# Attention of a two-layer encoder step, re-cut from single heads to pairs of heads

## The chip, the cores and the metric

The kernel runs on one core of a Trainium2 chip. A core has a matrix engine (TensorE, PE in the profile; its weight loads are listed as PEld), VectorE (DVE), ScalarE (ACT), GpSimd (POOL), and SyncE (SP), which issues transfers. The engines run their own instruction streams in order and meet at semaphores. The metric is the time of one execution on the device in microseconds (us), the median of several runs.

## The reference

One inference step of a hybrid encoder for two request groups: 1024 prompt frames and 64 sample frames, model width 1024, two layers. Layer 0 (even) has two parallel groups of eight heads of width 64: A, sparse attention in which an indexer scores keys and each query keeps the 256 best (144 for the sample), and B, band attention over nine chunks of 64 frames with a learned bias. Layer 1 (odd) has 16 heads of sliding-window attention C with two key-value heads and a learned sink. Each layer ends in a SwiGLU network. What the attention stages compute, cut to its core:

```
rel    = relu(einsum('btnd,bsd->btns', iq, ik))           # indexer, layer 0, A
score  = where(admissible, einsum('btns,btn->bts', rel, iw), -inf)
sel    = top_k(score, 256)                                # keys each query keeps
logits = einsum('btkgd,btskd->btkgs', q, k[sel]) * 64 ** -0.5
out_A  = einsum('btkgs,btskd->btkgd', softmax(logits), v[sel])
logits = einsum('bctkgd,bcskd->bckgts', q, k) * 64 ** -0.5 + bias   # B (C: no bias, a sink)
out    = einsum('bckgts,bcskd->bctkgd', softmax(where(valid, logits, -inf)), v)
h      = h + concatenate([out_A, out_B]) @ w_out
h      = h + (silu(g) * u) @ w_ffn_out                    # g, u = split(rmsnorm(h) @ w_ffn_in)
```

All data are float32. The large projections split both operands into two rounded parts and add three products; the attention products run in plain float32, for which the trace shows two MATMUL records for each product (and one for each transpose).

## The kernel before

The 1088 frames are nine tiles of 128 (tile 0 holds the 64 sample frames). The program runs even projections (0 to 434 us), even attention (to 892), output projection and feed-forward network, then the same for the odd layer (odd attention from 1948 to 2163).

Attention is a list of jobs, one for each kind and tile. `EVEN_JOBS` has 18: A1 to A8, A0, B0 to B8, in a mixed order. `ODD_JOBS` has C0 to C8. A job attends with its 128 queries to `blocks` of 128 keys: t blocks for A of tile t, up to 5 for B and for tile 0, at most 2 for C. `width` is the number of key columns. A job is cut into steps. In the even layer a step is one head (8 steps a job, 144 in all), in the odd layer four heads (36 in all). `Plan` (L142) writes out what each engine does around step n; the loops of the engines all run over n:

- TensorE (`pe_attention`, L925): logits of step n, one matmul for each head and key block with the query half (64 partitions) as stationary operand (L967), into `s_banks[n % 2]`; transposes of q and k of the next job through bank 7 (L949); transposes of the probabilities of step n - 2, in groups of four blocks through banks 4 and 5 (L980); values of step n - 3 (L996), with the transposed probabilities stationary and all 128 columns of a value pair moving, of which half is used; transposes of finished outputs (L949).
- VectorE (`dve_attention`): `mask_logits(n)` adds mask or bias and finds the row maximum (L1824 in the even layer, L1798 to L1807 in the odd), then in the even layer some items of the top-k search, a bisection over the bits of the threshold (`topk_item`, L1658 and its neighbours). `spread_over_steps` (L219) deals these items to the steps by an estimated free time. Then the inverse of the row sums (L1785) and the low part of a finished output (L1836).
- ScalarE (`act_attention`): copies one head's result out of bank 6 (L1275), copies out of bank 7 (L1241 to L1259), transposed probabilities into SBUF (L1286), exponentials with row sums (L1305, L1299).
- GpSimd (`pool_attention`): multiplies eight heads' results by the inverse row sums (L1509).

So an output goes: values, copy of each head, multiplication on GpSimd, transposes, high part on ScalarE, low part on VectorE. A product waits in TensorE's queue for what its predecessors need, in the written order: the logits of step n wait for the masks of step n - 2. Semaphores carry names such as `qk_mm` (logits done), `logit` (masked), `prob` (exponentials), `pt_mm` and `pt_out` (transposed, copied), `pv_mm` (values).

## Time and profile before

| what | us |
|---|---|
| median of 3 runs | 3089.8 (3089.21 to 3094.53) |
| span of the profiled execution | 3078.3 |
| TensorE busy in it | 2938.4 |
| VectorE busy | 1300.4 |
| ScalarE busy | 954.8 |
| GpSimd busy | 837.9 |
| even attention, from the first transpose to the output projection | 434 to 892 |
| odd attention | 1948 to 2163 |

The span runs from the first to the last instruction; the median of the timed runs is 11.5 us longer, which is what lies around it (the profiled execution's own time is not listed apart from its span). A matmul's busy time is modelled past the next one's start, so a busy TensorE may still have room; the time between the starts of two instructions is the surer measure. Idle time of an engine that nothing waits for costs nothing.

### The profile page before, as it was taken

The page shows a single profiled execution, that of the slowest core. Times are in us where ns is not written, and L with a number is a line of the kernel's source. Part 1 is how long each engine was busy: PE and PEld are TensorE (multiplying, and loading weights), DVE is VectorE, ACT ScalarE, POOL GpSimd, SP SyncE. Part 2 cuts the span into 40 slices and gives each one's busy share as a digit, 9 for nine tenths or more (in the row PEclk, how much of TensorE's full clock was granted, in tenths as well). Part 3 has the DMA queues.
Part 4 walks back from the last instruction along what each step waited for, and adds up shares of the span by engine and source line. Part 5 has one row for each costly group of instructions (what it writes and reads, how often), then busy time and mean ns, then how long its engine had stood idle before and what let it go on. Part 6 is the DMA issues. An engine that isn't in the chain of part 4 may idle for free. (4 is left out here: it accounts for less than half of the span.)

```text
span 3078.3 us, 46663 instructions
## 1 busy us (share of the span) xinstructions
PE 2938.4 (95%) x17655; PEld 2739.9 (89%) x17655; DVE 1300.4 (42%) x2804; ACT 954.8 (31%) x2297; POOL 837.9 (27%) x886
## 2 busy tenths in 40 slices
PE   4999999999999999999999989899999999999999
PEld 4766678889999899999999978799999999999998
DVE  6448986766424222222222255465241222222223
ACT  3355415555542211112111151377232111111110
POOL 7577710000022211112221067201222212211110
PEclk8999987899999999999999989899999999999999
DMA  4211240010120111111111023100101111111111
GB/s 137 64 44 54 76 152 25 27 36 27 34 85 28 42 42 41 41 41 41 54 55 41 14 60 102 61 28 9 42 28 56 55 42 42 52 46 42 42 42 59
DMA packets 90945, 154.54 MB, mean 50 GB/s; under 512 B 12240, under 2 KB 27472, under 8 KB 90640
## 3 DMA queue, kind: packets, MB, share of 16 engines
q1 hardware_dynamic: 72832, 128.74, 13.6%
q10 hardware_dynamic: 17936, 23.35, 2.2%
q8 instruction: 122, 2.00, 0.3%
q14 instruction: 55, 0.45, 0.0%
HBM read 127.13 MB, written 24.92 MB: 49 GB/s over the span
## 5 line engine op out<-in xcount | busy, mean ns | idle before, releaser
L797 PE MATMUL s_banks<-act_hi,ring_hi 128*128 128x352 f32 (+1 forms) x2496 | 825.3, 331 | 15.9 <-POOL ring_lo L1497 8.1
L799 PE MATMUL s_banks<-act_hi,ring_lo 128*128 128x352 f32 (+1 forms) x2496 | 818.4, 328 | 0.0
L798 PE MATMUL s_banks<-act_lo,ring_hi 128*128 128x352 f32 (+1 forms) x2496 | 817.9, 328 | 0.0
L1497 POOL TENSOR_TENSOR ring_lo<-raw,ring_hi 128x512 fp32r<-128x512 f32 x264 | 335.2, 1301 | 1223.0 <-ACT ring_hi L1327 1221.5
L797 PEld LDWEIGHTS s_banks<-act_hi,ring_hi 128*128 128x128 f32 x2496 | 471.4, 189 | 25.8 <-POOL ring_lo L1497 15.0
L798 PEld LDWEIGHTS s_banks<-act_lo,ring_hi 128*128 128x128 f32 x2496 | 473.3, 190 | 1.0 <-issue 0.3
L799 PEld LDWEIGHTS s_banks<-act_hi,ring_lo 128*128 128x128 f32 x2496 | 471.3, 189 | 0.0
L1886 DVE TENSOR_TENSOR silu_out<-silu_out,s_banks 128x384 f32<-128x384 f32 x132 | 70.2, 532 | 857.1 <-ACT silu_out L1341 857.0
L1897 DVE TENSOR_TENSOR xT<-xT,bank 128x352 f32<-128x352 f32 (+1 forms) x480 | 253.2, 532 | 191.9 <-PE bank L799 191.9
L797 PE MATMUL bank<-hT_hi,ring_hi 128*128 128x352 f32 (+1 forms) x960 | 313.6, 327 | 0.0
L799 PE MATMUL bank<-hT_hi,ring_lo 128*128 128x352 f32 (+1 forms) x960 | 313.6, 327 | 0.0
L1341 ACT ACTIVATE silu_out<-s_banks 128x384 f32<-128x384 f32 x132 | 62.7, 475 | 789.9 <-PE s_banks L799 789.8
L879 PE MATMUL s_banks<-ring_hi,act_hi 128*128 128x512 f32 (+2 forms) x648 | 250.8, 387 | 23.9 <-POOL ring_lo L555 16.8
L1327 ACT ACTIVATE ring_hi<-raw 128x512 fp32r<-128x512 f32 x264 | 152.4, 623 | 378.8 <-PE bank L799 272.8
L880 PE MATMUL s_banks<-ring_hi,act_lo 128*128 128x512 f32 (+2 forms) x648 | 244.7, 378 | 0.0
L881 PE MATMUL s_banks<-ring_lo,act_hi 128*128 128x512 f32 (+2 forms) x648 | 244.3, 377 | 0.0
L1509 POOL TENSOR_TENSOR o_tok<-o_tok,row_inv 128x512 f32<-128x512 f32 x36 | 38.1, 1057 | 614.5 <-DVE row_inv L1785 614.5
L1658 DVE TENSOR_SCALAR_CACHE_REDUCE count_flags<-score,candidate 128x1024 bf16<-128x1024 f32 (+4 forms) x217 | 198.5, 923 | 3.4
L879 PEld LDWEIGHTS s_banks<-ring_hi,act_hi 128*128 128x128 f32 x648 | 126.4, 195 | 62.8 <-issue 25.9
L797 PEld LDWEIGHTS bank<-hT_hi,ring_hi 128*128 128x128 f32 x960 | 180.3, 188 | 0.0
L799 PEld LDWEIGHTS bank<-hT_hi,ring_lo 128*128 128x128 f32 x960 | 180.2, 188 | 0.0
L1286 ACT ACTIVATE PT<-bank 128x512 f32<-128x512 f32 (+3 forms) x292 | 131.3, 490 | 146.0 <-PE bank L980 145.5
(161 smaller groups left out, 4403.4 us busy)
## 6 DMA issues: line engine op xcount, KB each, us to landing
raw<-in_w_up SPq DMA_DIRECT2D x176, 256.0 KB, 2.9
raw<-in_w_down SPq DMA_DIRECT2D x88, 256.0 KB, 3.5
raw<-in_w_even SPq DMA_DIRECT2D x40, 256.0 KB, 2.7
raw<-in_w_out SPq DMA_DIRECT2D x32, 256.0 KB, 2.9
scratch_cq<-p_out ACTq DMA_DIRECT2D x18, 256.0 KB, 2.0
q_tok<-scratch_cq SPq DMA_DIRECT2D x9, 512.0 KB, 3.4
xT<-in_xT SPq DMA_DIRECT2D x8, 544.0 KB, 5.2
out_yT<-xT SPq DMA_DIRECT2D x8, 544.0 KB, 2.7
```

Of the source, the lines that this page charges most:

```text
L797: pe.matmul(out, w_hi, x_hi, start=first, stop=False)
L798: pe.matmul(out, w_hi, x_lo, start=False, stop=False)
L799: return pe.matmul(out, w_lo, x_hi, start=False, stop=last)
L879: pe.matmul(out, act_hi[:, k, c0:c1], ring_hi[:, sl, 0:width], start=(k == 0), stop=False)
L880: pe.matmul(out, act_lo[:, k, c0:c1], ring_hi[:, sl, 0:width], start=False, stop=False)
L881: mm = pe.matmul(out, act_hi[:, k, c0:c1], ring_lo[:, sl, 0:width], start=False, stop=(k == KT - 1))
L1286: act.activation(b_["PT"][:, m % 2, 512 * x:512 * x + w], bank(4 + no % 2)[:, 0:w], ACT.Copy).then_inc(s.pt_out, 1)
L1327: act.activation(ring_hi[:, sl + k, :], raw[:, k % 4, :], ACT.Copy).then_inc(hi_done, 1)
L1497: pool.tensor_tensor(ring_lo[:, sl + k, :], raw[:, k % 4, :], ring_hi[:, sl + k, :].bitcast(F32), ALU.subtract).then_inc(lo_done, 1)
L1658: ins = dve.tensor_scalar(count_flags[phase][:, tiles.index(t) % 2, 0:w], sc, bound[:, c:c + 1], None, op, ALU.add, accum_out=at_least[:, ...
L1886: dve.tensor_tensor(s_, s_, bank(2 * (q % 2) + 1)[:, 0:w], ALU.mult).then_inc(h_made, 1)
L1897: dve.tensor_tensor(x, x, ps[:, 0:w], ALU.add).then_inc(dn_add, 1)
```

## The change

A step of the even layer is now a pair of heads (72 steps), whose queries and keys lie in the two partition halves. The odd layer keeps steps of four heads, taken as two pairs. Logits alternate between the halves, head x of the pair goes to `s_banks[x]`, and one matmul covers up to four adjacent key blocks (512 columns). In the value products the value half (64 columns) is stationary and the transposed probabilities move; the two heads of a pair write the lower and upper 64 partitions of one place in bank 6, which so holds the output already transposed, four pairs to a bank. ScalarE copies a whole bank at once (`copy_out`), GpSimd spreads the inverse row sums to 64 columns for each head, TensorE transposes that instead of the output, VectorE multiplies (`scale_out`), then come high and low part as before. Even lags are one step (transposes) and two (values) instead of two and three. The rows of the output weights are reordered on the host to fit.

```diff
-        self.group = 4 if kind == "C" else 1
+        self.group = 4 if kind == "C" else 2
         self.steps = self.heads // self.group
+        self.og_steps = 2 if kind == "C" else 4
...
-TR_LAG, PV_LAG, OUT_LAG = 2, 3, 4
...
+            elif j + 1 < len(jobs):
+                self.early[f + 2] += [("q", j + 1, 0)]
+                self.early[f + 3] += [("k", j + 1, 0)]
+            for i in range(job.steps // job.og_steps):
+                self.late[f + (i + 1) * job.og_steps - 1 + pv_lag] += [("o", j, i)]
+        self.groups = [(j, i) for j, job in enumerate(jobs) for i in range(job.steps // job.og_steps)]
...
-EVEN_PLAN, ODD_PLAN = Plan(EVEN_JOBS), Plan(ODD_JOBS)
+EVEN_PLAN, ODD_PLAN = Plan(EVEN_JOBS, 1, 2), Plan(ODD_JOBS, 2, 3)
...
-        free.append(max(530 * len(job.blocks), 2000) - 1.1 * job.width - 250)
+        free.append(max(680 * len(job.blocks), 2500) - 2.2 * job.width - 500)
...
+        def key_runs(job):
+            runs = []
+            for b, blk in enumerate(job.blocks):
+                rows = SAMPLE if job.t == 0 and b == len(job.blocks) - 1 else P
+                joins = b % 4 and (job.kind != "B" or band_block(blk) == band_block(job.blocks[b - 1]) + 1)
+                if joins:
+                    runs[-1][2] += rows
+                else:
+                    runs.append([b, P * b, rows])
+            return runs
...
+                return v_a[0:rows, blk, 64 * half:64 * half + 64], rows
...
+        def pairs_of(job, i):
+            if job.kind == "C":
+                return [(2 * i + m, 2 * (i % 2) + m, (m, 2 + m)) for m in range(2)]
+            return [(i, i, (0, 1))]
+        def logits_of(job, n, x):
+            if job.kind == "C":
+                return s_banks[n % 2][:, 256 * x:256 * x + 256]
+            return s_banks[x]
...
-                    pe.wait_ge(s.o_made, plan.count("o", use))
-                    src, cols = b_["o_tok"][j % 2][:, :], range(512 * i, 512 * i + 512, P)
+                    pe.wait_ge(s.inv_wide, plan.count("o", use))
+                    src, cols = b_["inv"][:, :, :].rearrange("p h d -> p (h d)"), range(0, 512, P)
...
-                if n >= 2:
-                    pe.wait_ge(s.logit, n - 1)
-                for x, head in enumerate(step_heads(job, i)):
-                    pair, half = q_pair(job, head)
-                    q = b_["qT"][64 * half:64 * half + 64, j % 2, P * pair:P * pair + P]
-                    for b in range(len(job.blocks)):
-                        kT, _, rows = key_ops(layer, job, head, b)
-                        c = stride_of(job) * x + P * b
-                        mm = pe.matmul(s_banks[n % 2][:, c:c + rows], q, kT, start=True, stop=True)
+                if job.kind == "C":
+                    if n >= 2:
+                        pe.wait_ge(s.logit, n - 1)
+                elif n:
+                    pe.wait_ge(s.logit, 2 * n)
+                for pair, _, heads_ in pairs_of(job, i):
+                    for b, c, width in key_runs(job):
+                        for half in range(2):
+                            q = b_["qT"][64 * half:64 * half + 64, j % 2, P * pair:P * pair + P]
+                            out = logits_of(job, n, heads_[half])[:, c:c + width]
+                            mm = pe.matmul(out, q, keys_of(job, pair, half, b, width), start=True, stop=True)
...
+                    if job.kind == "C":
+                        pe.wait_ge(s.prob, n + 1)
+                    else:
+                        pe.wait_ge(s.prob, 2 * n + 1 + group[-1][0])
                     if no >= 2:
                         pe.wait_ge(s.pt_out, no - 1)
-                    for m, (g, b) in enumerate(group):
-                        c = stride_of(job) * g + P * b
-                        mm = pe.transpose(bank(4 + no % 2)[:, P * m:P * m + P], b_["L"][n % 3][:, c:c + P], ident[:])
+                    for m, (h, b) in enumerate(group):
+                        mm = pe.transpose(bank(4 + no % 2)[:, P * m:P * m + P], probs_of(job, n, h, b), ident[:])
...
-                if n:
-                    pe.wait_ge(s.o_copy, n)
+                if i % job.og_steps == 0 and g:
+                    pe.wait_ge(s.o_copy, g)
                 nb = len(job.blocks)
-                for x, head in enumerate(step_heads(job, i)):
+                for pair, place, heads_ in pairs_of(job, i):
                     for b in range(nb):
-                        _, v, rows = key_ops(layer, job, head, b)
-                        c = P * (x * nb + b)
-                        mm = pe.matmul(bank(6)[:, P * x:P * x + P], b_["PT"][0:rows, n % 2, c:c + P], v,
-                                       start=(b == 0), stop=(b == nb - 1))
+                        for half in range(2):
+                            v, rows = values_of(job, pair, half, b)
+                            c = pt_at(job, n, heads_[half] * nb + b)
+                            mm = pe.matmul(bank(6)[64 * half:64 * half + 64, P * place:P * place + P], v,
+                                           b_["PT"][0:rows, c:c + P], start=(b == 0), stop=(b == nb - 1))
...
-            for n in range(n_steps + OUT_LAG + 1):
+            for n in range(n_steps + plan.tail):
                 if n < n_steps:
                     logits(n)
+                if 0 <= n - plan.pv_lag < n_steps:
+                    times_values(n - plan.pv_lag)
                 for use in plan.early[n]:
                     transposes(use)
-                if 0 <= n - TR_LAG < n_steps:
-                    transpose_probs(n - TR_LAG)
-                if 0 <= n - PV_LAG < n_steps:
-                    times_values(n - PV_LAG)
+                if 0 <= n - plan.tr_lag < n_steps:
+                    transpose_probs(n - plan.tr_lag)
...
+            def copy_out(g):
+                act.wait_ge(s.pv_mm, plan.last_step(g) + 1)
+                if g:
+                    act.wait_ge(s.o_lo, g)
+                act.activation(b_["y"][:, :], bank(6), ACT.Copy).then_inc(s.o_copy, 1)
...
+                act.wait_ge(s.o_scaled, g + 1)
+                src = b_["y"][:, :].rearrange("p (a b) -> p a b", a=4)[:, :, 0:c1 - c0]
+                act.activation(act_hi[:, k0:k0 + 4, c0:c1], src, ACT.Copy).then_inc(s.o_hi, 1)
...
+                for x in range(2):
+                    act.wait_ge(s.logit, 2 * n + x + 1)
+                    L = b_["L"][(2 * n + x) % 3][:, 0:w]
+                    act.activation(L, L, ACT.Exp, bias=neg_max[:, n % 6, x:x + 1], scale=-1.0,
+                                   accum_out=row_sum[:, j % 2, 2 * i + x:2 * i + x + 1]).then_inc(s.prob, 1)
...
-                out = b_["o_tok"][j % 2][:, 512 * i:512 * i + 512].rearrange("p (h d) -> p h d", h=8)
+            for g, (j, i) in enumerate(plan.groups):
+                pool.wait_ge(s.inv, (2 if plan.jobs[j].kind == "C" else 1) * (g + 1))
+                if g:
+                    pool.wait_ge(s.tr_mm, plan.use_no[("o",) + plan.groups[g - 1]] + 1)
                 inv = row_inv[:].rearrange("p (h o) -> p h o", o=1).to_broadcast([P, 8, HD])
-                pool.tensor_tensor(out, out, inv, ALU.mult).then_inc(s.o_made, 1)
+                pool.tensor_copy(b_["inv"][:, :, :], inv).then_inc(s.inv_wide, 1)
...
+                dve.wait_ge(s.prob, e + 1 if job.kind == "C" else 2 * e + 2)
...
+            def scale_out(g):
+                dve.wait_ge(s.o_copy, g + 1)
+                dve.wait_ge(s.tr_mm, plan.use_no[("o",) + plan.groups[g]] + 1)
+                y = b_["y"][:, :]
+                dve.tensor_tensor(y, y, bank(7), ALU.mult).then_inc(s.o_scaled, 1)
...
-                dve.tensor_tensor_reduce(b_["L"][n % 3][:, 0:w], s_banks[n % 2][:, 0:w], add, -HD ** -0.5, 3e38,
-                                         ALU.add, ALU.min, neg_max[:, n % 6, 0:1]).then_inc(s.logit, 1)
...
+                    m = 2 * n + x
+                    if m >= 3:
+                        dve.wait_ge(s.pt_mm, plan.probs_moved((m - 3) // 2, (m - 3) % 2))
+                    dve.tensor_tensor_reduce(b_["L"][m % 3][:, 0:w], s_banks[x][:, 0:w], add, -HD ** -0.5, 3e38,
+                                             ALU.add, ALU.min, neg_max[:, n % 6, x:x + 1]).then_inc(s.logit, 1)
...
+                if n + 1 in plan.late:
+                    for use in plan.late[n + 1]:
+                        invert_sums(plan.group_no[use[1:]])
+                for use in plan.late[n]:
+                    scale_out(plan.group_no[use[1:]])
                 if layer == 0 and n < n_steps:
-                    items = list(range(ITEMS_BY_STEP[n - 1] if n else ITEMS_BY_UNIT[-1], ITEMS_BY_STEP[n]))
-                for k in items:
-                    topk_item(dve, k, 1)
-                for use in plan.late[n]:
-                    out_lo(use)
+                    for k in range(ITEMS_BY_STEP[n - 1] if n else ITEMS_BY_UNIT[-1], ITEMS_BY_STEP[n]):
+                        topk_item(dve, k, 1)
...
-    d["w_out0"] = by_rows(np.asarray(i["w_out_even"])[0])
-    d["w_out1"] = by_rows(np.asarray(i["w_out_odd"])[0])
+    out_rows = np.concatenate([cols(0, pair_a), np.arange(512, 1024)])
+    d["w_out0"] = by_rows(np.asarray(i["w_out_even"])[0][out_rows])
+    d["w_out1"] = by_rows(np.asarray(i["w_out_odd"])[0][cols(0, pair_c)])
```

On TensorE, one head of job A5 (five blocks of keys) in the kernel before: five logit matmuls, five transposes of probabilities two heads back, five value matmuls three heads back. Numbers behind the tile names are buffers.

```order
L967 MATMUL s_banks<-kT_a,qT_124 128x128 [waits logit0]
L967 MATMUL s_banks<-kT_a,qT_124 128x128 x4
L980 MATMUL bank<-ident,L_1_130 128x128 [waits pt_out0,prob0]
L980 MATMUL bank<-ident,L_1_130 128x128 x3
L980 MATMUL bank<-ident,L_1_130 128x128 [waits pt_out0]
L996 MATMUL bank<-v_a,PT_132 128x128 [waits o_copy0,pt_out0]
L996 MATMUL bank<-v_a,PT_132 128x128 x4
```

The second step of job A5 in the changed kernel (two heads; values and transposes are of job B3, three blocks):

```order
L1005 MATMUL s_banks<-kT_a,qT_124 128x512 [waits logit0]
L1005 MATMUL s_banks<-kT_a,qT_124 128x512
L1005 MATMUL s_banks<-kT_a,qT_124 128x128 x2
L1038 MATMUL bank<-PT_132,v_b 64x128 [waits pt_out0]
L1038 MATMUL bank<-PT_132,v_b 64x128 x5
L1020 MATMUL bank<-ident,L_0_129 128x128 [waits pt_out0,prob0]
L1020 MATMUL bank<-ident,L_0_129 128x128 x3
L1020 MATMUL bank<-ident,L_0_129 128x128 [waits pt_out0,prob0]
L1020 MATMUL bank<-ident,L_1_130 128x128 x3
L1020 MATMUL bank<-ident,L_1_130 128x128 [waits pt_out0,prob0]
L1020 MATMUL bank<-ident,L_1_130 128x128
```

Four logit matmuls stand for two heads where ten stood. The values come ahead of the transposes now, of the step before last; the transposes are of the step just before, each group waits for its own head's exponentials, and the next logits wait for the masks of the step just issued.

On VectorE, in job A5 of the kernel before (ISA is the masking operation and the reading of its maximum):

```order
L1824 ISA L_2_131,neg_max<-s_banks,score 128x640 [waits pt_mm0,qk_mm0]
L1824 ISA neg_max 128x1
L1666 TENSOR_SCALAR enough<-at_least 128x2 [waits topk_step]
L1661 SCALAR_TENSOR_TENSOR candidate<-kth,enough 128x2 [waits topk_step]
L1658 TENSOR_SCALAR count_flags_118,at_least<-score,candidate 128x896 [waits topk_step]
L1785 RECIPROCAL row_inv<-row_sum 128x8 [waits o_made0,o_copy0]
L1824 ISA L_0_129,neg_max<-s_banks,score 128x640 [waits pt_mm0,qk_mm0]
L1824 ISA neg_max 128x1
L1669 TENSOR_TENSOR kth<-kth,enough 128x2 [waits topk_step]
L1658 TENSOR_SCALAR count_flags_118,at_least<-score,candidate 128x1024 [waits topk_step]
L1836 TENSOR_TENSOR act_lo<-bank,act_hi 128x4x128 [waits o_hi0]
```

And in the changed kernel, from the second step of A5:

```order
L1887 ISA L_2_131,neg_max<-s_banks,score 128x640 [waits pt_mm0,qk_mm0]
L1887 ISA neg_max 128x1
L1887 ISA L_0_129,neg_max<-s_banks,score 128x640 [waits pt_mm0]
L1887 ISA neg_max 128x1
L1844 TENSOR_TENSOR y_127<-y_127,bank 128x512 [waits tr_mm0,o_copy0]
L1713 SCALAR_TENSOR_TENSOR candidate<-kth,enough 128x2 [waits topk_step]
L1710 TENSOR_SCALAR count_flags_118,at_least<-score,candidate 128x896 [waits topk_step]
L1721 TENSOR_TENSOR kth<-kth,enough 128x2 [waits topk_step]
L1710 TENSOR_SCALAR count_flags_118,at_least<-score,candidate 128x1024 [waits topk_step]
L1887 ISA L_1_130,neg_max<-s_banks,score 128x640 [waits pt_mm0,qk_mm0]
L1887 ISA neg_max 128x1
```

Two masks stand together, and the second waits for `pt_mm`, the transposes of the first head of the step before. Behind them `scale_out` waits for the copy of the bank and for the transposed inverse, ahead of the step's top-k items.

## Rows read from the trace of the kernel before

**Rows 1.** The page: busy time of each engine, then tenths in 40 slices.
```profile
PE 2938.4 (95%) x17655; PEld 2739.9 (89%) x17655; DVE 1300.4 (42%) x2804; ACT 954.8 (31%) x2297; POOL 837.9 (27%) x886
...
PE   4999999999999999999999989899999999999999
DVE  6448986766424222222222255465241222222223
PEclk8999987899999999999999989899999999999999
```

**Rows 2.** Windows: length, busy of PE, PEld, DVE, ACT, POOL, clock, DMA share, GB/s.
```profile
434.00:892.00 458.00, 440.25 (x3230) 396.63 (x3231) 278.56 (x731) 246.49 (x717) 24.64 (x23) 0.92 0.13 43
1952.00:2165.00 213.00, 201.27 (x1516) 184.04 (x1517) 109.87 (x198) 144.62 (x481) 25.65 (x24) 0.93 0.09 28
2010.00:2140.00 130.00, 129.54 (x1074) 121.16 (x1074) 80.57 (x137) 97.82 (x328) 12.54 (x12) 1.00 0.07 21
```

**Rows 3.** Timeline, PE, one head of job A5: start, length, line, operation, count.
```profile
645.71 0.77 PE L980 MATMUL bank<-ident,L 128*128 128x128 f32 x5
646.31 1.28 PE L996 MATMUL bank<-v_a,PT 128*128 128x128 f32 x10
647.52 1.38 PE L967 MATMUL s_banks<-kT_a,qT 64*128 64x128 f32 x10
648.83 0.44 PE L980 MATMUL bank<-ident,L 128*128 128x128 f32 x2
```

**Rows 4.** Timeline, PE: two score pieces of one half, then of both halves.
```profile
292.50 1.77 PE L859 MATMUL bank<-ikT,iqT 64*128 64x448 f32 x4
...
300.82 1.02 PE L859 MATMUL bank<-ikT,iqT 64*128 64x448 f32 x4
```

**Rows 5.** VectorE by line in even attention: count, busy, mean ns, idle before.
```profile
L1658 DVE TENSOR_SCALAR_CACHE_REDUCE count_flags<-score,candidate 128x896 bf16<-128x896 f32 (+1 forms) x102 | 112.7, 1105 | 1.6
L1824 DVE CUSTOM_DVE_ANT_0 L<-s_banks,score 128x384 f32<-128x384 f32 (+6 forms) x56 | 48.8, 872 | 78.4 <-PE s_banks L967 78.3
L1824 DVE CUSTOM_DVE_ANT_0 L<-s_banks,bias 128x640 f32<-128x640 f32 (+5 forms) x72 | 48.0, 667 | 43.0 <-PE s_banks L967 42.7
L1836 DVE TENSOR_TENSOR act_lo<-bank,act_hi 128x512 fp32r<-128x512 f32 (+1 forms) x18 | 11.9, 660 | 20.7 <-ACT act_hi L1241 20.7
L1813 DVE SCALAR_TENSOR_TENSOR bias<-bias,band_mask 128x640 f32<-128x640 f32 x8 | 6.5, 818 | 2.6 <-PE s_banks L967 2.6
```

**Rows 6.** VectorE by shape in even attention: masks of three widths, a 512-wide two-input operation.
```profile
L1824 DVE CUSTOM_DVE_ANT_0 L<-s_banks,score 128x1024 f32<-128x1024 f32 x8 | 9.8, 1225 | 22.5 <-PE s_banks L967 22.5
L1824 DVE CUSTOM_DVE_ANT_0 L<-s_banks,score 128x896 f32<-128x896 f32 x8 | 8.7, 1092 | 18.9 <-PE s_banks L967 18.9
L1824 DVE CUSTOM_DVE_ANT_0 L<-s_banks,score 128x640 f32<-128x640 f32 x8 | 6.6, 825 | 6.2 <-PE s_banks L967 6.2
L1836 DVE TENSOR_TENSOR act_lo<-bank,act_hi 128x512 fp32r<-128x512 f32 x16 | 11.0, 690 | 19.5 <-ACT act_hi L1241 19.5
```

**Rows 7.** ScalarE by line in even attention: the copy of one head's result.
```profile
L1275 ACT ACTIVATE o_tok<-bank 128x64 f32<-128x64 f32 x144 | 31.5, 219 | 6.8 <-PE bank L996 6.7
```

**Rows 8.** Timeline, VectorE: first and last operation of one masking chain in odd attention.
```profile
2065.00 1.22 DVE L1798 TENSOR_TENSOR L<-s_banks,c_mask 128x1024 f32<-128x1024 f32 x1 [0.66 <-PE s_banks L967]
...
2067.70 0.16 DVE L1807 TENSOR_TENSOR raw_max<-neg_max,neg_sinks 128x4 f32<-128x4 f32 x1
```

**Rows 9.** Windows of 10 us in even attention, columns as in rows 2.
```profile
440.00:450.00 10.00, 7.23 (x24) 5.04 (x23) 8.41 (x39) 4.04 (x18) 1.14 (x1) 0.50 0.80 281
490.00:500.00 10.00, 10.00 (x65) 8.83 (x65) 6.43 (x22) 5.74 (x19) 0.00 (x0) 0.82 0.26 80
550.00:560.00 10.00, 8.13 (x53) 6.12 (x52) 9.12 (x18) 5.71 (x25) 1.04 (x1) 1.00 0.22 80
560.00:570.00 10.00, 9.14 (x40) 7.90 (x39) 6.72 (x18) 4.12 (x16) 0.00 (x0) 0.59 0.00 1
600.00:610.00 10.00, 9.03 (x64) 7.39 (x63) 8.05 (x24) 5.99 (x24) 0.69 (x1) 1.00 0.00 0
```

248 lines of the change are left out of this document (121 added, 127 removed).

## The prediction

> **What bounds the kernel now.** The page comes first. TensorE is busy 95% of the span, VectorE 42%, and in the slices of the two attention stages TensorE is still full [rows 1]. The windows of the stages then show how much the others have to do there: in the 458 us of even attention VectorE is busy 279 and ScalarE 246, in the 213 us of odd attention 110 and 145 [rows 2]. The list by line says whom VectorE waits for: ahead of its masks it sits idle over 120 us, for the logits of TensorE [rows 5]. So TensorE's order of matmuls sets both stages, and the other engines have room, VectorE 180 us of it in the even layer.
>
> The timeline of one head gives the prices. In A5 (five blocks) ten value records take 1.21 us from the first start to the next group's, ten logit records 1.31, five transposes 0.60 [rows 3]: a record of 128 columns costs 0.112, a transpose 0.11, the group of logits 0.2 more and the others up to 0.1. A block costs a head 0.22 + 0.11 + 0.22 us.
>
> **The change part by part.** *Logits.* The half that a head does not use lies idle now. Score pieces in the projection stage show what two halves do: two pieces in one half (four records of 448 columns) take 1.77 us, two in opposite halves 1.02 [rows 4], so the second runs beside the first. The logits of a pair therefore cost what one head's cost: 0.22 us a block (moving columns stay, only repeated weight loads go) + 0.2.
>
> *Values.* Two records of 128 columns a head and block as before, but with 64 stationary columns, and the two heads in opposite column halves. No row shows column halves. Bounds: one after the other, 0.45 us a block and pair; side by side, 0.22. I take 0.22, as the nearest row is that of the row halves [rows 4], and keep the other as a rival. The Trainium skill, "TensorE: Matmul & The Clock Gate", part 3 on packing, gives 2.38 for three column tiles; at that efficiency (0.79, an estimate from the page) values would cost 0.28 and the time below would rise by about 8 us.
>
> *Transposes* of probabilities stay, 0.22 a block and pair. The inverse sums are transposed in place of the outputs, four and four. With q and k this is 0.4 us a step (9 to 12 transposes a job of four steps). A pair step of n blocks so costs TensorE 0.66n + 0.8 us where two heads cost 1.12n + 1: with 304 blocks of pairs in 72 steps, 259 us in place of about 410. The order puts the values ahead of the transposes, so a step passes three shapes of matmul where it passed two; from values to logits the starts lie 0.20 apart where 0.11 is the rule, from transposes to values there is no gap [rows 3], and I have charged 0.1 for the new one, 11 us of TensorE over 108 steps, most of it beside VectorE's work. The Trainium skill, "TensorEngine Tiling (Array Packing)", key properties, says that a change of tiling mode, not of tile, drains the array, which speaks against three shapes in a step. By it the 0.1 is due each time; if the new change were as free as the one from transposes to values, the sum would be about 3 us less. The 0.09 above agrees with the rule, no row shows column tiles.
>
> *VectorE becomes the bound of the even layer.* Its work doesn't shrink: 279 us [rows 2] plus 18 multiplications of 512 columns (0.69 each, the price of another two-input operation of that size that reads a bank [rows 6]), 12 us: 291. Of this A7 and A8, which have no top-k items left, hold 8 x 1.225 + 8 x 1.092 + 3 = 22 [rows 6]; to the end of B8 it is 269. (A mask costs 0.16 us + 1.04 ns a column, from the widths in rows 6. All 144 take some 102; with 12 for low parts, 7 for biases [rows 5] and 4 for inverses that leaves about 155 for the items, 2.4 for each of 64 steps.) Two things are added. Once a job `scale_out` stands behind the masks and waits until ScalarE, after the last transposed probabilities, has copied the bank: transposes of the second head 0.6, their copy 0.5, the bank's copy 0.6, while a mask takes 0.8 [rows 6], so 0.8 us x 16 = 13; the items are queued behind it. And a second mask waits for the transposes of the first head of the step before, which TensorE issues only after logits and values; at five blocks this loop (1.3 + 1.2 + 0.9 + 0.2 + mask 0.8 + 0.2 = 4.6) is just under VectorE's step (masks 1.65, 2.4 of items, group work 0.6 = 4.7), so it decides only where items are few: 6 us. In sum 288. In A7 and A8 the loop sets the step: 1.74 + 1.64 + 1.1 + 1.09 + 0.2 = 5.8 and 1.96 + 1.86 + 1.1 + 1.23 + 0.2 = 6.4, four each, 49. Head and tail of the stage (first q, last mask to the last low part): 12, an estimate from the same durations. Together 349 at the full clock.
>
> *Clock.* TensorE fell to 1.2 GHz as the stage began, behind a pause, and was granted 2.4 GHz again only between 490 and 500; it fell once more after B1, when 550 to 560 held 53 matmuls, and stayed up at 600 to 610 with 64 [rows 9]. With VectorE as bound TensorE idles in the short jobs, so I expect 1.2 GHz from the start into B0, and from B1 and B2 on into the job behind. There a step costs 1.3n + 1.6 where that exceeds VectorE's: A3 5.6 against 4.1, A4 6.9 against 4.4, half of B0, which also makes the biases (1.6 a step [rows 5]), 8.2 against 6.2, half of A0 8.2 against 4.5, B3 5.6 against 4.1: 6 + 10 + 4 + 8 + 6 = 34 us. Bounds: 0 and, with the whole stage at 1.2 GHz, 180 (below). Even attention 383, less 458: -75.
>
> *ScalarE* gives up 144 copies of one head's result (31.5 us [rows 7]) for 18 of a bank; at some 230 us of 383 it stays covered. *GpSimd* spreads instead of multiplying, once a job, ahead of need. SP's queue is passed by nothing; the loads of a job wait for values of an older job, and the shortest lead, that of B6, is one step: at most 1 to 2 us.
>
> *Odd layer.* A steady step is 1074 / 44.25 = 24.3 in 130 us, 5.35 each; ScalarE is busy 4.03 of it [rows 2]. After: TensorE two pairs of two blocks, logits 1.1, values 1.0, transposes 1.0, others 0.5 = 3.6. VectorE 2.86 for the chain of a step [rows 8] and half of (0.69 + 0.69 + 0.4) = 3.75. ScalarE as before, 4.0: it swaps two copies of part of a bank for one of the whole. So ScalarE is next; with three engines so close I add 0.35 for waits among them, the ends being 0 and the full 1.35: 4.35. Over 32 full steps 1.0 x 32, less 2 at the ends: -30.
>
> The rest of the program (projections, feed-forward network, 2400 us) is not touched. Sum: -105 against the profiled execution's 3078.3, and the same against 3089.8, whose 11.5 us lie outside the span: 2985 us.
>
> **Rivals.** *The column halves run one after the other* (for: no row shows them; against: the row halves). Values cost 0.22 more a block and pair: five-block steps take 5.7 us by the loop, the even stage 46 more, of which 14 comes back since a fuller TensorE keeps its clock; odd steps 4.5 on TensorE, 13 us in all: 3030.
>
> *The clock costs nothing* beyond what the kernel before lost too, VectorE alone decides: 2951.
>
> *The clock stays low, and the kernel is slower.* TensorE, waiting for VectorE in every step, is held at 1.2 GHz through the even stage. Every step then costs 1.3n + 1.6 or VectorE's longer time: 2 x 259 plus 10 for the short jobs, plus 12: 540, 82 more than before, less 30 in the odd layer: 3142. It decides from 139 us of clock loss on (458 + 30 - 349). Against it: at 1.2 GHz these jobs fill TensorE, and it was granted 2.4 GHz again from such stretches [rows 9].
>
> *Nothing runs side by side*, logits included: 1.1n + 0.8 a step on TensorE and the loops serial on top, about the old time, 3090. Against it: rows 4.
>
> **How the numbers follow.** Forecast 48% (2985, its own range 2960 to 3015), column halves in turn 20%, no clock loss 17%, low clock 8%, nothing beside 7%. The range 2940 to 3055 takes the first three with their spread and leaves out 15%. A change under 0.2%, 6 us, could not be told from none. Faster: 48 + 20 + 17 and a third of the last, 87%; same 4%; slower 8% and the rest of the last, 9%.
>
> **What would show it.** Logit records of the two halves starting a few ns apart, and value records likewise: two of 128 columns within 0.12 us. A five-block value group of a pair 1.2 us long; 2.3 would mean halves in turn. VectorE near full to the end of B8 and TensorE waiting for `logit` there, the reverse of now; `scale_out` waiting about 0.8 us for the bank's copy. Granted clock half in A1 to A4, B1 and B2. An odd step of 4.35 us with ScalarE over 90% busy. Wrong would be: VectorE under 80% busy in the first 64 steps of the even stage, or a clock at half in the long jobs.

## The result and the profile after

| | before | changed |
|---|---|---|
| median of the timed runs, us | 3089.5 (3087.1 to 3094.5, 4 runs) | 2939.7 (2930.0 to 2942.2, 4 runs) |
| ratio to before, with its interval | | 0.9511 [0.9497, 0.9525] |
| profiled span, us | 3078.3 | 2939.5 |
| up to the even attention | 434.5 | 440.5 |
| even attention | 457.2 | 366.4 |
| even output, feed-forward, odd projection | 1056.6 | 1056.1 |
| odd attention | 214.5 | 151.9 |
| odd output and feed-forward | 911.4 | 920.7 |

An attention stage is counted from the first transpose of queries to the first matmul of the output projection. The kernel is 150 us faster where 105 was forecast; 2939.7 lies just outside the range (2940 to 3055). The two attentions gave 153 us. The stages that the change does not touch are 15 us longer in this profile. Against that, the profiled execution of before was a quick one. Runs of both kernels list about 2 us between their time and their span (2941.4 and 2939.5 here), so the 3078.3 us of before stand for about 3080, 9 us under its median; of the 11.5 us that were taken to lie around the span, most are this. The profiled execution of the changed kernel was 2 us over its median, and together the three nearly cancel.

The page of the changed kernel, against [rows 1]:

```profile
PE 2728.8 (93%) x16695; PEld 2469.9 (84%) x16695; DVE 1316.4 (45%) x2840; ACT 932.4 (32%) x2105; POOL 826.9 (28%) x886
...
PE   4899997788899999999999989799999999999998
...
DVE  6438998888433122222222265684412222222223
ACT  3345505566722211111111151595221111111110
PEclk8999997899999999999999999999999999999999
```

In slices 7 to 11, the even attention, TensorE is no longer full; VectorE stands at 8 in the first four of them and at 4 in the last, where A7 and A8 have no top-k items left. Windows of the stages (length, busy of PE, PEld, DVE, ACT, POOL, clock, DMA share, GB/s): even attention, odd attention, A1 to the end of B8, the middle of the odd layer. They answer to [rows 2].

```profile
440.50:806.80 366.30, 295.12 (x2525) 208.53 (x2525) 284.89 (x748) 229.70 (x542) 17.01 (x23) 0.90 0.16 52
1862.90:2014.80 151.90, 132.82 (x1258) 100.04 (x1258) 120.69 (x223) 138.99 (x462) 21.21 (x23) 0.96 0.13 41
447.50:749.40 301.90, 243.76 (x2035) 172.02 (x2037) 261.56 (x704) 186.86 (x459) 10.10 (x15) 0.88 0.14 45
1920.00:1981.00 61.00, 58.99 (x578) 45.33 (x579) 54.57 (x97) 60.99 (x204) 7.74 (x8) 1.00 0.11 34
```

VectorE is busy 87% of A1 to B8; in the middle of the odd layer ScalarE has next to no idle time (60.99 of 61 us). TensorE in the timeline, one step of A5 with two heads, against one head in [rows 3]:

```profile
612.17 1.35 PE L1005 MATMUL s_banks<-kT_a,qT 64*128 64x512 f32 x8
613.45 1.31 PE L1038 MATMUL bank<-PT,v_a 128*64 128x128 f32 x20
614.69 0.66 PE L985 MATMUL bank<-ident,q_tok 128*128 128x128 f32 x4
615.19 1.04 PE L1020 MATMUL bank<-ident,L 128*128 128x128 f32 x8
617.13 0.41 PE L1020 MATMUL bank<-ident,L 128*128 128x128 f32 x2 [0.91 <-ACT PT L1345]
```

From start to start the logits of two heads take 1.28 us and their values 1.24, what one head took before. The records of the two halves start 6 to 7 ns apart, in the logits and in the values. What VectorE waits for from A1 to the end of B8 (waiter, what ended the wait, us, times, longest):

```profile
DVE L L1887 <- PE bank L1020: 20.3, 25, 2.6
DVE y L1844 <- ACT y L1300: 11.2, 14, 1.0
DVE L L1887 <- PE s_banks L1005: 0.8, 3, 0.4
```

Before, the masks waited for logits [rows 5]; now they wait for transposes (a free `L` buffer), and `scale_out` for ScalarE's copy of the bank, 0.8 us each time as forecast.

### The profile page after: what moved, and what is told of

Its sections match the earlier page's. It is cut to its first block and busy times, and to the rows that moved or that the text cites. A ratio compares the mean times of both kernels' runs of the same rounds, so it can differ in the third digit from the quotient of the medians.

```text
span 2939.5 us, 44414 instructions
## 1 busy us (share of the span) xinstructions
PE 2728.8 (93%) x16695; PEld 2469.9 (84%) x16695; DVE 1316.4 (45%) x2840; ACT 932.4 (32%) x2105; POOL 826.9 (28%) x886
## 5 line engine op out<-in xcount | busy, mean ns | idle before, releaser
L895 PE MATMUL s_banks<-ring_hi,act_hi 128*128 128x512 f32 (+2 forms) x648 | 251.5, 388 | 24.7 <-POOL ring_lo L571 16.6
L1561 POOL COPY inv<-row_inv 128x512 f32<-128x512 f32 x36 | 28.0, 779 | 463.2 <-DVE row_inv L1837 463.2
L814 PE MATMUL bank<-hT_lo,ring_hi 128*128 128x352 f32 (+1 forms) x480 | 156.8, 327 | 0.0
```

Of the source, the lines that this page charges most:

```text
L814: pe.matmul(out, w_hi, x_lo, start=False, stop=False)
L895: pe.matmul(out, act_hi[:, k, c0:c1], ring_hi[:, sl, 0:width], start=(k == 0), stop=False)
```

## The experiments

All start from the changed kernel. "Even", "odd" and "last" are stages of the profile as above ("last": odd output and feed-forward, untouched by every edit); the ratio is to the kernel before.

| run | median us | ratio, interval | even | odd | last |
|---|---|---|---|---|---|
| changed | 2939.7 | 0.9511 [0.9497, 0.9525] | 366.4 | 151.9 | 920.7 |
| e1 values in turn | 2979.1 | 0.9641 [0.9612, 0.9671] | 398.7 | 157.9 | 918.7 |
| e2 logits in turn | 2965.4 | 0.9592 [0.9551, 0.9632] | 397.4 | 154.5 | 907.2 |
| e3 logits by block | 2936.0 | 0.9496 [0.9465, 0.9526] | 369.3 | 153.7 | 910.1 |
| e4 thin items | 2895.8 | 0.9370 [0.9340, 0.9401] | 323.3 | 152.0 | 916.7 |
| e5 fill | 2949.3 | 0.9535 [0.9510, 0.9561] | 376.3 | 151.9 | 909.0 |
| e6 scale behind items | 2936.3 | 0.9504 [0.9481, 0.9527] | 364.2 | 151.9 | 920.2 |
| e7 odd high part on GpSimd | 2940.0 | 0.9511 [0.9486, 0.9536] | 364.6 | 151.0 | 921.7 |
| e8 transposes first | 2992.5 | 0.9671 [0.9641, 0.9702] | 413.3 | 152.0 | 918.1 |
| e9 odd low part on GpSimd | 2953.9 | 0.9548 [0.9521, 0.9574] | 365.7 | 161.8 | 925.8 |
| e10 odd both parts | 2939.8 | 0.9522 [0.9498, 0.9545] | 367.2 | 150.1 | 920.7 |
| e11 less fill | 2925.6 | 0.9466 [0.9444, 0.9488] | 365.4 | 151.9 | 908.8 |
| e12 e10 and e11 | 2926.8 | 0.9464 [0.9444, 0.9483] | 366.4 | 150.1 | 910.7 |
| e13 changed again | 2935.2 | 0.9503 [0.9478, 0.9529] | 367.0 | 152.5 | 923.6 |
| e14 fill in four jobs | 2934.5 | 0.9505 [0.9484, 0.9526] | 365.3 | 152.0 | 911.8 |
| e15 less fill again | 2926.5 | 0.9474 [0.9453, 0.9494] | 367.0 | 151.9 | 908.8 |

The last column scatters over 19 us from kernel to kernel though nothing in it is edited. Where the edit does not touch the stage, the even column lies between 364.6 and 367.2 (changed, e7, e9, e10, e13), the odd one between 151.9 and 152.5. So an experiment is read in its stage, not in its total, and an even attention within 3 us of another is not told from it.

**Do the halves run side by side? (e1, e2, e3)**

```diff
# e1
-                    for b in range(nb):
-                        for half in range(2):
+                    for half in range(2):
+                        for b in range(nb):
# e3: joins = False in key_runs; e2: that, and half outside of the key runs
```

> The changed kernel, with the value products of a pair in another order: all blocks of the first head, then all blocks of the second, instead of the heads alternating block by block. The same matmuls and the same result. Theory (two column halves run beside each other only where neighbouring matmuls lie in opposite halves): the value group of a five-block pair goes from 1.24 us to about 2.3, the step of the odd layer from 3.84 us to about 4.5 (TensorE 3.6 + 0.9), the odd attention from 152 us to about 172 and the even one from 366 to 395-415; in all 2980 to 3020 us against 2940. Rival (the order does not matter, the gain of the values lies in the 64 stationary columns themselves): within 6 us of 2940, and the group stays at 1.24 us.

> The changed kernel with one logit matmul for each block of 128 keys, all of the lower partition half, then all of the upper one. The same result. Theory (row halves run beside each other only as neighbours): 0.11 us more a block and pair, so the logit group of five blocks goes from 0.8-1.3 us to about 1.3 and more, the odd step from 3.84 to about 4.05 (TensorE becomes its bound), the even steps of four and more blocks gain up to 0.5 us each where the wait of the second mask sets them: 2952 to 2975 us. Rival (order does not matter): within 6 us of 2940.

> The changed kernel with one logit matmul for each block of 128 keys and the halves alternating block by block, so that the joining of blocks to matmuls of up to 512 columns is taken away alone. The same result. Theory (the moving columns cost, the joining saves only repeated weight loads that run under the matmuls): 2934 to 2947 us, no change that can be told. Rival (each of the added weight loads, 0.19 us long, is in the way): 10 us or more slower, and the group of five blocks longer by over 0.3 us.

TensorE in a five-block step, of e1, e2 and e3 in this order:

```profile
617.05 2.02 PE L1038 MATMUL bank<-PT,v_a 128*64 128x128 f32 x20
619.00 0.66 PE L985 MATMUL bank<-ident,q_tok 128*128 128x128 f32 x4
```
```profile
618.69 2.16 PE L1005 MATMUL s_banks<-kT_a,qT 64*128 64x128 f32 x20
620.78 1.31 PE L1038 MATMUL bank<-PT,v_a 128*64 128x128 f32 x20
```
```profile
611.01 1.39 PE L1005 MATMUL s_banks<-kT_a,qT 64*128 64x128 f32 x20
612.32 1.31 PE L1038 MATMUL bank<-PT,v_a 128*64 128x128 f32 x20
```

In turn, one head's records behind the other's, the same twenty records take 1.95 us (values) and 2.09 us (logits) instead of 1.24 and, in e3, 1.31; the even attention grows by 32 us in e1, and in e2 by 28 over e3. Joining blocks alone (e3) is worth 0.03 us a group: right as expected. In e2 the whole fell into its range (2965 us), but not by its parts: the group grew by 0.8 us, 0.16 a block where 0.11 was expected, and the odd step stayed at 3.83 us where 4.05 was. Two things in e1 were not as expected: values in turn cost 0.7 us a group and not 1.1, and the steady odd step stayed (3.82 us against 3.81). Both have one reason, read from the spacing of the records: the second head's first record starts at 617.76, the first head's last at 618.08, so that three or four records of each run still lie side by side. With two blocks a head, in the odd layer, nearly all do: its value group grows from 1.02 to 1.08 us. So e1 did not load TensorE in the steady odd steps and says nothing of its slack there. The 6 us by which the odd attention grew in e1 lie in its first eight steps (32.0 us against 26.4), in the four value groups of job C0 (2.89 us each against 1.47).

**What bounds the even layer? (e4, e6, e8)**

```diff
# e4, in topk_item, and a threshold of 16 for the count in this stage
-                c, w = TOPK_TILES.index(t), score_width(t)
+                c, w = TOPK_TILES.index(t), (64 if phase else score_width(t))
# e6: the loop over scale_out(...) stands behind the loop over topk_item(...)
# e8: even layer, transpose_probs(n, lo, hi)
                     logits(n)
+                transpose_probs(n - plan.tr_lag, 0, 2)
                 times_values(n - plan.pv_lag)
...
-                transpose_probs(n - plan.tr_lag)
+                transpose_probs(n - plan.tr_lag, 2)
```

> The changed kernel with the top-k items of the even attention stage working on 64 columns of the scores instead of 512 to 1024: all instructions and their waits stay, but the selection is made from 64 columns, so this part of the computation is left out. It takes about 115 us from VectorE between the first mask of job A1 and the end of B8. Theory (VectorE bounds that stretch, 262 us busy of 302): it falls to about 247 us, where the loop of the second mask (18.7 us a job of five blocks) and, in short jobs, VectorE's fixed work are next; the whole at 2870 to 2905 us. Rival (TensorE, its clock and the waits among the engines set the stretch, VectorE is only busy beside them): less than 20 us gained, 2920 us or more.

The window from the first mask of A1 to the end of B8 in e4:

```profile
445.10:703.90 258.80, 224.72 (x2035) 158.79 (x2037) 162.48 (x704) 185.06 (x459) 9.33 (x15) 0.97 0.17 55
```

VectorE has 99 us less to do (162 for 262), the stretch is 43 us shorter (259 for 302): less than the theory's 55, more than the rival's 20. Split by the first mask of each job, A1 to B3 fall from 158 to 124 us, A5 to B8 only from 144 to 135, half of it in A6. In the long jobs B5, B6, B7 and B8, with next to no items, a job still takes 19.5 to 20.1 us. So VectorE sets the short jobs. Part of their 34 us can be the clock's, since half clock (explained below) from A1 on fell with it, from 72 us to 17; what that is worth is put at about 11 us below. In the long jobs (A5 to B8) the masks wait 38.1 us for transposes in e4 where they waited 11.0. That points at the loop mask, exponential, transposes, next mask as what sets them; it is read from these waits, and no run made the loop shorter.

> The changed kernel with VectorE's multiplication of a finished bank (scale_out) put behind the top-k items of its step instead of ahead of them. Theory (VectorE bounds the even layer to the end of B8, so its 11 us of waiting for the bank's copy are on the path, and the items can cover them): 8 to 12 us faster, 2928 to 2934 us, the wait in that place under 0.2 us each. Rival (the wait only goes elsewhere: the later multiplication makes the masks or the low part wait): within 4 us of 2940.

VectorE's waits over the same stretch in e6:

```profile
DVE L L1887 <- PE bank L1020: 30.5, 40, 1.5
DVE bias L1874 <- PE s_banks L1005: 0.3, 1, 0.3
```

The 11.2 us of `scale_out` are gone from the list, and the masks' wait for transposes has grown from 20.3 to 30.5; the even attention is 2 us shorter, no more than its scatter. The rival held: this wait had stood beside the loop, not on top of it.

> The changed kernel with the first two groups of transposed probabilities of the step before put ahead of the values of the step before last on TensorE, in the even layer alone. The second mask of a step waits for these transposes. Theory (this loop costs VectorE the 20 us that its masks wait for transposes up to the end of B8, and sets A7 and A8): these waits fall below 8 us, A7 and A8 from 46.6 us to about 42, the whole 12 to 20 us faster, 2920 to 2928. Rival (the transposes now wait on TensorE for the exponentials, with the values queued behind them, and the loop is as long as before or longer): no gain, up to 20 us slower.

TensorE's waits in the even attention, of the changed kernel and of e8:

```profile
PE s_banks L1005 <- DVE neg_max L1887: 44.1, 41, 2.9
PE bank L1020 <- ACT PT L1345: 18.7, 39, 0.9
```
```profile
PE bank L1022 <- ACT PT L1350: 45.1, 40, 1.8
PE bank L1022 <- ACT L L1337: 26.7, 53, 1.8
PE s_banks L1005 <- DVE neg_max L1892: 23.0, 18, 2.5
```

The rival held, and beyond its bound: 47 us more in the even attention. In the order of the change the values fill TensorE while ScalarE makes the exponentials; with the transposes ahead, TensorE stands 27 us waiting for exponentials, and 45 for copies in place of 19. VectorE's masks do wait less for transposes (17 us in the whole stage against 33), but `scale_out` now waits 41 us for the copy of the bank, up from 19.

**What bounds the odd layer? (e7, e9, e10)**

```diff
# e7: out_hi of the odd layer leaves ScalarE; in pool_attention, behind the spreading of inv
+                    pool.wait_ge(s.o_scaled, g + 1)
+                    pool.tensor_copy(act_hi[:, 4 * i:4 * i + 4, c0:c1], src).then_inc(s.o_hi, 1)
# e9: out_lo leaves VectorE; e10: both
+                    pool.wait_ge(s.o_hi, g + 1)
+                    pool.tensor_tensor(act_lo[...], src, act_hi[...], ALU.subtract).then_inc(s.o_lo, 1)
```

> The changed kernel with the copy of the scaled output to the high part of the odd layer (18 of 512 columns) made by GpSimd, which idles there, instead of by ScalarE. Theory (ScalarE alone sets the steady odd step, 3.84 us, and TensorE and VectorE have slack): the step goes to about 3.58 us, the odd attention from 152 us to 143-145, the whole to 2929-2934 us. Rival (three engines are equally full, the next one holds the step above 3.75): 3 us or less.

> The changed kernel with the low part of the scaled output (18 subtractions of 512 columns) of the odd layer made by GpSimd instead of VectorE. In the steady odd layer two steps take 7.7 us; ScalarE's instructions follow each other there without a gap and add up to 7.65 us by the distances of their starts, VectorE's to 7.2 and 0.5 of waiting for ScalarE's copy of the bank. Theory (both are at the end of their room, and either alone gives nothing back): two steps stay at 7.6 to 7.7 us, the odd attention at 150 to 153, the whole within 4 us of 2940. Rival (VectorE alone sets the step, which the run without the high part on ScalarE would also allow): two steps at 7.1 to 7.2, the odd attention 143 to 145, 8 us faster.

> The changed kernel with the high part (from ScalarE) and the low part (from VectorE) of the scaled output of the odd layer both made by GpSimd. Theory (ScalarE and VectorE together set the odd step): two steps go from 7.7 us to 7.1-7.2, the odd attention from 152 us to 142-145, the whole 6 to 10 us faster, 2930 to 2934. Rival (TensorE, or a wait that neither sum shows, is next at once): two steps above 7.5 us, less than 4 us gained.

The distance of the masks, over 24 steady steps, is 3.81 us in the changed kernel, 3.72 in e7, 3.72 in e10; in e9 it is 4.12. Windows of 61 us in the middle of the stage, e7 and e10:

```profile
1916.00:1977.00 61.00, 59.73 (x600) 46.51 (x598) 56.22 (x101) 59.11 (x202) 13.32 (x17) 1.00 0.11 34
```
```profile
1916.00:1977.00 61.00, 59.72 (x598) 46.46 (x596) 51.85 (x93) 59.08 (x200) 20.55 (x25) 1.00 0.11 34
```

ScalarE was the bound, by a hair: with 0.26 us a step taken from it the step falls by 0.09, and ScalarE is no longer full (59.1 of 61 us). What is then taken from VectorE as well (56.2 to 51.9 us busy) changes nothing. That TensorE is next there is read from its busy time, 98% (3.65 us a step by that; 3.6 in the forecast); no run took work from it in these steps. The theories of e7 and e10 left TensorE out. Both rivals held in the gain (0.9 and 1.8 us in the odd attention), though the step of 3.72 us lies just under their bounds of 3.75 and half of 7.5. e9 came out slower, as neither its theory nor its rival expected. The trace shows a reason, GpSimd and VectorE in e9:

```profile
1944.20 1.27 POOL L1569 TENSOR_TENSOR act_lo<-y,act_hi 128x512 fp32r<-128x512 f32 x1 [5.48 <-ACT act_hi L1311]
```
```profile
1944.68 0.80 DVE L1872 SCALAR_TENSOR_TENSOR neg_max<-raw_max,neg_sinks 128x4 f32<-128x4 f32 x1
1945.52 0.16 DVE L1875 TENSOR_TENSOR raw_max<-neg_max,neg_sinks 128x4 f32<-128x4 f32 x1
```

An operation of VectorE on four columns, 0.16 us elsewhere, lasts until GpSimd's subtraction ends (1945.47), and ScalarE's exponentials wait for it. The Trainium skill, "SBUF — State Buffer", Who interferes with whom, says that a VectorE instruction with two inputs from SBUF contends with a GpSimd instruction that reads SBUF, and calls this contention an exclusive lock; the trace agrees. In the steady steps one such small operation in every two steps is stretched, by 0.64 or 0.96 us, 0.40 a step on average; the step grew by 0.31. In e10 the same subtraction fell beside VectorE's mask and maximum, and the small operations kept their 0.16.

**What is the half clock worth? (e5, e11 to e15)**

"Half clock" is time in which the granted clock of TensorE is 0.5, 1.2 GHz in place of 2.4. The "fill" is idle matmuls that keep TensorE at work while it waits.

```diff
+                    fills = {"A1": 14, "A2": 11, "A3": 6, "B1": 18, "B2": 11, "B3": 6}
+                    for _ in range(fills.get(job.kind + str(job.t), 0) if i or j < 4 else 0):
+                        pe.matmul(s_banks[_ % 2][:, 512:640], ident[:], ident[:], start=True, stop=True)
                     pe.wait_ge(s.logit, 2 * n)
# e11, e15: A1 4, A2 4, A3 5, B1 6, B2 4, B3 5; e14: without B1 and B2; e12: e11 and e10
```

> The changed kernel with 6 to 18 idle matmuls of 128 columns a step in the short jobs A1, A2, A3, B1, B2 and B3 of the even layer, written to a part of the logit banks that nothing reads, ahead of the wait for the masks, so that TensorE keeps working where it waits for VectorE. Theory (VectorE sets these jobs, and the 72 us of half clock cost it little): half clock falls to under 40 us, the even attention from 366 us to 354-366, the whole 2926 to 2940 us. Rival (the clock still costs the 34 us that the forecast gave it): the even attention falls below 340 us, the whole below 2915. Third way (the added matmuls are in the way of the logits): slower by up to 20 us.

A3, from its first mask to that of A4, in the changed kernel and in e5:

```profile
477.20:493.00 15.80, 12.54 (x77) 7.88 (x79) 12.95 (x44) 9.88 (x27) 0.61 (x1) 0.74 0.10 35
```
```profile
478.80:492.70 13.90, 13.27 (x114) 9.79 (x114) 12.73 (x45) 9.67 (x27) 0.61 (x1) 1.00 0.10 30
```

At the full clock A3 is 1.9 us shorter. In all, half clock in the even attention fell from 75 to 21 us, and yet it grew by 10 us: in A1, A2, B1 and B2 the fill was in the way (2.1, 2.3, 7.5 and 3.6 us). So the third way held. Taking for each of A2, A3, B0, B1, A0, B3, A6 and B8 the run in which it had least half clock (for B1 the least without a fill in it), the changed kernel loses 11.5 us to it, of which no run got back all. This is an estimate: the best of several runs for each job, and B1 and A0 still had 6.3 and 3.4 us of half clock there.

> The changed kernel with 4 to 6 idle matmuls of 128 columns a step in the jobs A1 to A3 and B1 to B3, a third of those tried before, which had kept the clock up but were in the way in A1, A2, B1 and B2. Theory (the half clock costs the even layer some 8 us in all, as the jobs without it showed: A3 13.9 us against 15.8, B3 14.1 against 16.1, A6 24.3 against 25.9): half clock falls from 72 us to 20-45, the even attention from 366 to 358-365, the whole 0 to 8 us faster. Rival (the clock costs the 34 us of the forecast): more than 20 us faster.

> The last two together: both parts of the odd layer's output on GpSimd, and 4 to 6 idle matmuls a step in the short even jobs. The effects lie in different stages and should add: 2924 to 2936 us, faster than the changed kernel by 4 to 16 us. Rival (neither is worth anything beyond the scatter of a run): within 4 us of 2940.

> The changed kernel itself, beside the next two on the same chip. Theory (the 14 us are scatter of untouched stages): its median lies anywhere from 2926 to 2942, within 6 us of the kernel with the fill in the same call. Rival (the fill is worth 14 us): 2936 to 2942, at least 9 us above the fill.

> Idle matmuls in A1, A2, A3 and B3 alone (4, 4, 5 and 5 a step), none in B1 and B2, where they had made the jobs 2.3 and 0.9 us longer. By the jobs without half clock (A2 1.1, A3 1.9, B3 2.4 us less) the even attention falls from 366 to 359-363 us, the whole 3 to 7 us below the changed kernel of the same call. Rival (the clock falls elsewhere instead, as in B1 and B4 with the other fill): even attention 364 to 368, no gain.

> The kernel with 4 to 6 idle matmuls a step in A1 to A3 and B1 to B3 once more. Theory (scatter): even attention 364 to 367 us, the whole within 6 us of the changed kernel in the same call. Rival (worth 14 us in the whole): 2920 to 2930 us, at least 9 below it.

With less fill the half clock is 41 to 51 us, and the even attention 365 to 367: nothing gained that can be told from scatter. A2, A3 and B3 are 5.4 us shorter together, but B1 and B2, with the fill in them, are 2.3 and 0.9 longer, and the clock fell in B4 instead (1.6 us longer). Even so e11, e12 and e15 are the fastest kernels that compute everything, 9 to 14 us below the changed one. In their profiles the difference lies in the last stage (909 to 911 us against 921 and 924), where TensorE waits less for the low part of the weights, which GpSimd makes; of e13 and e15:

```profile
PE s_banks L813 <- POOL ring_lo L1550: 16.3, 10, 3.5
```
```profile
PE s_banks L813 <- POOL ring_lo L1553: 9.4, 7, 3.5
```

e2, e3 and the kernel before have the shorter last stage too, without any fill, and e14 has it with a total no better than e13's. What in a program makes its weights come later there is open. So e11, at 14 us below the changed kernel, lies between its two bounds (8 and 20), and e12 fell into its range by luck: its two stages, 366.4 and 150.1 us, gave 2 us of the 13. For e13 and e15 the stage speaks for the theory (367.0 us in both, no gain), the distance of the totals, 8.7 us, for neither bound; the rival of e14 held (365.3).

## Why the prediction was wrong

Right were the mechanisms. Logits and values run side by side (1.28 and 1.24 us a group of five blocks; 1.3 and 1.2 forecast), which e2 and e1 show by taking it away; the rival of column halves in turn is refuted. Its price of 45 us was not tested: e1 cost 39 with part of the two runs still side by side. The estimate from the Trainium skill's 2.38 ("TensorE: Matmul & The Clock Gate", part 3 on packing) is not borne out: two column halves took 1.24 us, one head before 1.21. The third change of shape costs what was charged: from logits to values the starts lie 0.20 us apart, the rule is 0.11. VectorE's work in the even layer did not shrink, `scale_out` waits 0.8 us, A7 and A8 take 47 us (49 forecast), and in the odd layer ScalarE became the bound. What failed is the size of terms of the sum.

*The step that failed is the odd layer* (step from 5.35 to 4.35, -30; measured -62.6), 33 us of the 48 by which the two attentions were missed. Its three parts:
- The price of ScalarE. 4.03 us came from 24.3 steps in 130 us, counted by TensorE's records; by the distance of the masks, 5.26 us, it was 24.7 steps, so 3.96 us of ScalarE each. And it had pauses in that kernel, 36 in the 130 us. The last instruction ahead of a pause shows its full length; without pauses the starts are closer than the lengths, by some 0.1 us each time, which makes 0.15 a step. ScalarE in the changed kernel (start, length, line):

```profile
1944.16 0.19 ACT L1323 ACTIVATION_READ_ACCUMULATOR L<-L,neg_max 128x1 f32 x1
1944.25 0.49 ACT L1323 ACTIVATE L<-L,neg_max 128x256 f32<-128x256 f32 x1
1944.65 0.19 ACT L1323 ACTIVATION_READ_ACCUMULATOR L<-L,neg_max 128x1 f32 x1
1944.74 0.49 ACT L1323 ACTIVATE L<-L,neg_max 128x256 f32<-128x256 f32 x1
...
1945.82 0.57 ACT L1280 ACTIVATE qT<-bank 128x512 f32<-128x512 f32 x1
1946.30 1.06 ACT L1345 ACTIVATE PT<-bank 128x512 f32<-128x512 f32 x2
```

  An exponential with its sum comes every 0.49 us (lengths 0.49 + 0.19), a copy of 0.57 takes 0.48 of the queue. So two steps need 7.65 us, 3.83 each.
- The 0.35 us for waits among three nearly full engines: none came. ScalarE is never without work in the steady steps (60.99 of 61 us). That the lags of two and three steps see to this is likely; no run changed them.
- The ends. "Over 32 full steps 1.0 x 32, less 2 at the ends" left out that the first eight steps had been the slowest. From the first mask to the ninth took 42.8 us before and 26.4 now, from the last mask to the output projection 18.1 and 13.4: 21 us. Windows from the first mask to the ninth, before and changed (columns as above), then a value group of job C0 and one of a later job, before and changed:

```profile
1959.98:2002.81 42.83, 42.16 (x235) 35.79 (x235) 17.20 (x38) 25.89 (x96) 2.09 (x2) 0.79 0.13 39
1872.81:1899.20 26.39, 22.93 (x210) 16.23 (x209) 18.26 (x43) 23.47 (x87) 1.37 (x3) 0.97 0.27 85
```
```profile
1982.83 3.30 PE L996 MATMUL bank<-v_c,PT 128*128 128x128 f32 x16
2060.60 1.95 PE L996 MATMUL bank<-v_c,PT 128*128 128x128 f32 x16
```
```profile
1884.42 1.54 PE L1038 MATMUL bank<-PT,v_c 128*64 128x128 f32 x16
1943.79 1.09 PE L1038 MATMUL bank<-PT,v_c 128*64 128x128 f32 x16 [0.16 <-ACT PT L1345]
```

  Before, TensorE was full there (42.2 of 42.8 us), 18 us of it at half clock, and had more to do: the second key block of C0 has 64 rows, so its value records change between 128 and 64 partitions, and the starts lie 0.20 us apart at each change. By the starts, sixteen such records took 3.14 us against 1.78 for a later job. With the heads alternating block by block there are fewer changes, and a group takes 1.47 us against 1.02; half clock is down to 2 us. Why the clock rises sooner now was not tested.

From the ninth mask to the last (27 steps, 3.78 us each against 5.26) it is 39.8 us, where 27 were forecast; with the ends, and 1.7 us ahead of the first mask, that makes the 62.6. So 13 us of the miss lie in the steady steps and 20 in the ends.

*The second error is the clock term of the even layer*: 34 us forecast, about 11 measured, by the estimate above. I had taken five jobs to lie at 1.2 GHz whole or half. A4, the dearest with 10 us, stayed at 2.4 GHz from end to end in this profile. In A3, B0, A0 and B3 the clock did fall, but for 6 to 8 us of each, and cost 1.9, 0.8, 1.0 and 2.4 us where 6, 4, 8 and 6 were forecast. Half clock from A1 on was 72 us, nearly as much as before (69); in the short jobs VectorE, busy 139 of the 158 us from A1 to B3, covers most of it. One sign of being wrong came true in small: in the long jobs A6 and B8 the clock was at half for 3.4 us each.

*The loop of the second mask* was put at 6 us; with the masks waiting 20 us for transposes, and the long jobs hardly faster in e4, it seems to carry more; how much was not measured apart. VectorE was busy 262 us to the end of B8 and not 269. The stretch came out at 302 us, 20 under its 322 (288 + 34): less the 262 and the 11 of `scale_out` that leaves 29 us for clock and loop, which had 40 in the forecast. Head and tail of the stage were 18 us, not 12.

## What to carry to other kernels

Price an engine that is about to become the bound by the distances of its starts in a stretch where it has no pause; a sum of lengths, or a busy time from a kernel in which it waits, is too high. Count the steps by the distances of one instruction of each step, too, not by the number of records. Price the first steps of a stage apart from its steady state: there another engine is the bound, and here they held a quarter of the gain. A wait that stands beside a loop through other engines is not worth its length (e6), and moving small work to an idle engine gives back only the distance to the next full one (e7, e10), or costs time when the two engines get in each other's way (e9).

## What the runs showed that was not expected

- Runs of matmuls to opposite halves overlap at their border even when they are issued in turn: three or four records of ten in e1; runs of four records, as in the odd layer, nearly whole (1.08 us against 1.02).
- GpSimd's subtraction of 512 columns (1.27 us) stretched a VectorE operation on four columns from 0.16 to 0.80 us, in other steps to 1.12 (e9).
- The last feed-forward stage took 907 to 926 us in kernels that are alike there; the waits for the low part of the weights, 7 to 16 us in the profiles compared, go with it, and so, less closely, does half clock there (15 to 41 us). Its cause stays open.
